# A new order for the first tiles and for the retention, with later requests for four weight blocks

## The edit

Four things are done.

- In the first stage ScalarE squares only tiles 0 to 4 before it evicts k; the squares of tiles 5 to 7 stand between the evictions of k, q and the first conformer block. That block's second half comes before the first chunk's v and g.
- In every stage k's second half is computed before the second conformer block's first half instead of after it, in banks 6 and 7. VectorE does the last two steps of q's second rotation earlier in chunk 3.
- The layer norm's mean goes to banks 6 and 7 and waits for the values of the last block, not for their squares.
- The requests for q, cf0, v and g stand behind the roots of x tiles 3, 4, 5 and 6; before they stood behind 1, 2, 3 and 4. That for cf1 stands behind tile 7.

```diff
 # tensor_prog: qk
-                b, free = banks.take(("qk",) + key, qk_act, key, 2)
+                b, free = banks.take(("qk",) + key, qk_act, key, 2, at=6 if (which, pt) == ("k", 1) else None)
 # tensor_prog: ret
                 for i in range(8):
+                    if i == 0 and s == 0:
+                        cf_front(s, 0, 1)
                     ret_vg(s, i)
-                    if i == 0:
+                    if i == 0 and s > 0:
                         cf_front(s, 0, 1)
-                        cf_front(s, 1, 0)
                     ret_scores(s, i)
                     if i == 0:
                         qk(s, "k", 1)
+                        cf_front(s, 1, 0)
 # tensor_prog: ln
-                    b, free = banks.take(("ln",) + key, ln_act if what == "m" else ln_dve, (s, "msq") if what == "m" else (s, "var"), 2)
+                    if what == "m":
+                        b, free = banks.take(("ln",) + key, ln_act, (s, "msq"), 2, at=6)
+                    else:
+                        b, free = banks.take(("ln",) + key, ln_dve, (s, "var"), 2)
...
-                        pe.wait_ge(cf_act, (s, 3, pt, "csq"))
+                        pe.wait_ge(cf_act, (s, 3, pt, "cb" if what == "m" else "csq"))
 # scalar_prog
-            for t in range(8):
+            for t in range(4):
                 square_x((0, "m", t))
-                if 1 <= t <= 4:
+                if t >= 1:
                     evict((0, "m", t - 1))
+            evict((0, "m", 3))
             for s in range(NS):
+                if s == 0:
+                    square_x((0, "m", 4))
                 qk(s, "k", 0)
                 if s == 0:
-                    evict((s, "m", 4))
+                    square_x((0, "m", 5))
+                    evict((0, "m", 4))
                 qk(s, "q", 0)
-                evict((s, "m", 6 if s > 0 else 5))
-                cf_front(s, 0, 0)
-                for t in range(7 if s > 0 else 6, 8):
-                    evict((s, "m", t))
+                if s == 0:
+                    square_x((0, "m", 6))
+                    evict((0, "m", 5))
+                    cf_front(s, 0, 0)
+                    square_x((0, "m", 7))
+                    for t in range(6, 8):
+                        evict((0, "m", t))
+                    cf_front(s, 0, 1)
+                else:
+                    evict((s, "m", 6))
+                    cf_front(s, 0, 0)
+                    evict((s, "m", 7))
                 for i in range(8):
                     ret_front(s, i)
                     if i == 0:
-                        cf_front(s, 0, 1)
+                        if s > 0:
+                            cf_front(s, 0, 1)
+                        qk(s, "k", 1)
                         cf_front(s, 1, 0)
-                        qk(s, "k", 1)
 # vector_prog
                 for i in range(8):
                     if i == 0:
                         cf_front(s, 0, 1)
-                        cf_front(s, 1, 0)
                     ret_front(s, i)
                     if i % 4 == 0:
                         decay(s, i // 4)
                     if i >= 1:
                         ret_gate(s, i - 1)
-                    if 1 <= i <= 5:
+                    if i == 3:
+                        sine(s, "q", 1)
+                        rotated(s, "q", 1)
+                    if i == 0:
+                        cf_front(s, 1, 0)
+                    elif i <= 5:
                         cf_front(s, (i + 2) // 2, i % 2)
...
-                    elif i == 3:
-                        sine(s, "q", 1)
-                        rotated(s, "q", 1)
 # pool_prog
             for t in range(8):
                 root_x((0, "m", t))
-                if t < 6:
+                if t in (0, 3, 4, 5, 6):
                     load_after(-1, 1)
```

## The computation

```python
h = rmsnorm(x, norm_mix_pre[l])
proj = h @ w_in[l]
(q, k, v, g_ret, sc_b, sc_c, sc_x, cf_a, cf_b, gate_logits) = jnp.split(proj, split_idx, axis=-1)
...
qh, kh = rotary(q), rotary(k) * (RET_QK_DIM ** -0.5)
o = head_groupnorm(retention_chunkwise(qh, kh, vh))      # 4 heads, chunks of 128 tokens
y_ret = (jax.nn.silu(g_ret) * o) @ w_ret_out[l]
y_sc = (sc_b * causal_dwconv(sc_c * sc_x, sc_conv_w[l])) @ w_sc_out[l]
c = causal_dwconv(cf_a * jax.nn.sigmoid(cf_b), cf_conv_w[l], cf_conv_b[l])   # 31 taps
y_cf = jax.nn.silu(layernorm(c, cf_ln_g[l], cf_ln_b[l])) @ w_cf_out[l]
merged = gates[:, :, 0] * y_ret + gates[:, :, 1] * y_sc + gates[:, :, 2] * y_cf
x = x + rmsnorm(merged @ w_o[l], norm_mix_post[l])
...
up = causal_dwconv(rmsnorm(x, norm_ffn_pre[l]) @ w_up[l], ffn_conv_w[l])
gate, val = jnp.split(up, 2, axis=-1)
x = x + rmsnorm((jax.nn.silu(gate) * val) @ w_down[l], norm_ffn_post[l])
```

## Baseline

| what | value |
|---|---|
| time, median of 3 | 2250.89 us (2249.1 to 2252.64) |
| the profiled execution's own time | 2249.81 us |
| span of its slowest core (core 6) | 2248.3 us |
| TensorE matmuls busy | 2140.1 us (95%) |
| VectorE, ScalarE, GpSimd busy | 57%, 38%, 24% |
| granted TensorE clock, mean of core 6 | 0.988 |
| chain that ended last | TensorE 85%, VectorE 7%, issue 3%, DMA 2%, ScalarE 1% |
| weight requests in the opening, k, q, cf0, v, g, cf1 | 13.80, 17.30, 19.70, 23.10, 30.78, 35.26 us |
| rate of the DMA in the first fortieth of the span | 186 GB/s |

### One profiled run, no edit

The page is one execution under the profiler, slowest core; times in us unless marked ns, Lnnn a source line. Parts: engine busy times, 40 slices in busy tenths (PEclk is TensorE's granted clock), DMA queues, the critical chain, the costliest instruction groups (busy, mean ns, idle before and its releaser), DMA issues.

```text
span 2248.3 us, 32305 instructions; the slowest of 8 cores (2237.1 to 2248.3 us)
## 1 busy us (share of the span) xinstructions
PE 2140.1 (95%) x11144; PEld 999.3 (44%) x11352; DVE 1281.5 (57%) x1876; ACT 858.0 (38%) x1305; POOL 548.3 (24%) x649
## 2 busy tenths in 40 slices
PE   3899999999999999999989999999999999999998
PEld 2444444444444444444444444444444444444443
DVE  2755447773474445777347354677635734468752
ACT  3352226442335223544234422444324442254431
POOL 1111015442211102444211110344421110034420
PEclk9999999999999999999999999999999999999999
DMA  8644345871155443785335534287503354329511
GB/s 186 135 88 75 69 78 96 143 119 29 38 119 93 74 75 57 136 136 99 108 105 120 103 64 79 42 154 125 106 1 82 91 98 85 72 54 162 104 29 57
DMA packets 56720, 206.92 MB, mean 92 GB/s; under 512 B 9584, under 2 KB 9712, under 8 KB 50416
## 3 DMA queue, kind: packets, MB, share of 16 engines
q0 software_dynamic: 31680, 148.91, 38.9%
q1 hardware_dynamic: 24880, 55.92, 9.0%
HBM read 319.68 MB, written 8.39 MB: 146 GB/s over the span
## 4 chain that ended last, share of the span: by engine, by line
PE 85%; DVE 7%; issue 3%; DMA 2%; ACT 1%; POOL 0%; SPq 0%; DVEq 0%; ACTq 0%; POOLq 0%
PE PS L646 25%; PE PS L597 14%; PE PS L695 13%; PE PS L516 7%; PE PS L609 7%; PE PS L551 5%; PE PS L625 4%; PE PS L566 2%; PE PS L394 2%; DMA X<-x 2%; PE PS L409 2%; PE PS L415 2%; PE PS L380 1%; PE PS L528 1%; DVE arena L924 1%
## 5 line engine op out<-in xcount | busy, mean ns | idle before, releaser
L646 PE MATMUL PS<-HT,RING 128*128 128x512 bf16 x2760 | 608.1, 379 | 15.4 <-ACT HT L748 5.1
L646 PEld LDWEIGHTS PS<-HT,RING 128*128 128x128 bf16 x2816 | 274.4, 98 | 342.4 <-issue 14.8
L597 PE MATMUL PS<-HT,RING 128*128 128x512 bf16 x1504 | 359.9, 379 | 1.7
L864 ACT ACTIVATE arena<-PS,PVt 128x1024 f32<-128x1024 f32 x176 | 195.7, 1114 | 298.0 <-PE PS L646 298.0
L695 PE MATMUL PS<-arena 128*128 128x512 bf16 x1376 | 304.7, 379 | 2.3 <-POOL arena L1348 0.6
L1168 DVE SCALAR_TENSOR_TENSOR arena<-PS,PVt,arena 128x1023 f32<-128x1023 f32 x176 | 225.7, 1282 | 119.8 <-ACT FH L866 71.7
L1348 POOL TENSOR_TENSOR arena<-arena 128x1024 bf16<-128x1024 f32 x88 | 206.9, 2351 | 347.0 <-DVE arena L1171 171.5
L1132 DVE SCALAR_TENSOR_TENSOR arena<-arena,PS 128x512 f32<-128x512 f32 x192 | 132.0, 687 | 254.8 <-PE PS L609 237.8
L854 ACT ACTIVATE arena<-PS 128x512 f32<-128x512 f32 x192 | 113.7, 596 | 357.1 <-PE PS L597 349.1
L1171 DVE SCALAR_TENSOR_TENSOR arena<-PS,PVt,arena 128x1022 f32<-128x1022 f32 x176 | 225.4, 1281 | 18.4
L1273 POOL DMA_DIRECT2D RING<-wst x176 | 100.7, 576 | 543.4 <-PE PS L609 463.4
(11 more groups left out here) (101 smaller groups left out, 2093.4 us busy)
## 6 DMA issues: line engine op xcount, KB each, us to landing
RING<-wst POOLq DMA_DIRECT2D x112, 512.0 KB, 7.7
RING<-wst POOLq DMA_DIRECT2D x32, 1152.0 KB, 10.2
arena<-wst POOLq DMA_DIRECT2D x44, 512.0 KB, 9.6
arena<-arena SPq DMA_DIRECT2D x256, 65.8 KB, 2.6
RING<-wst POOLq DMA_DIRECT2D x16, 1024.0 KB, 9.1
RING<-wst POOLq DMA_DIRECT2D x16, 768.0 KB, 15.2
X<-x SPq DMA_DIRECT2D x16, 512.0 KB, 4.6
arena<-arena SPq DMA_DIRECT2D x64, 128.0 KB, 2.3
```

Of the source, the lines that this page charges most:

```text
L597: t = pe.e.matmul(PS[:, b, :], lhsT=Wg[:, kc, br * 128:(br + 1) * 128], rhs=HT[:, kc, sl], start=kc == 0, stop=kc == 7)
L646: u = pe.e.matmul(PS[:, at[gv] + pt, :], lhsT=W[:, kc, gv * 128:(gv + 1) * 128], rhs=HT[:, kc, pt * 512:(pt + 1) * 512], start=kc == 0, st ...
L864: a = act.e.activation(out=ACC[j % 2][gv], in_=pair(("up",) + key), func=AF.Copy, scale=PV[:, l, c:c + 1])
```

## Expected

TensorE, busy for 95% of the span, was taken to bound the kernel. Terms of 7 + 17 + 4 + 5 = 33 us, 27 expected to survive, gave a likeliest time of 2224 us, between 2211 and 2240.

## Timing with the edit

Run time went down by 0.94%.

| | before | after |
|---|---|---|
| time, median of 4 | 2249.99 us (2248.79 to 2252.64) | 2229.61 us (2228.14 lowest) |
| median without the execution named below | 2249.99 us | 2229.03 us |
| ratio, 95% interval | | 0.9906 [0.9886, 0.9925] |
| the profiled execution's own time | 2249.81 us | 2229.03 us |
| span of its slowest core | 2248.3 us (core 6) | 2227.5 us (core 4) |

The change is worth 21.0 us.

The account below looks back on a forecast made before the run.

Parts of the forecast that it names:

- The stated sum: Whole kernel: gains of 7, 17, 4 and 5 us add to 33 us, 27 expected to survive as scores can meet unfinished rotation.
- The rotation's term: Retention, fifth chunk's scores: moving VectorE's last rotation ahead removes their wait and slow matmuls, 4.3 us per stage, 17 in all.
- 2 us of new wait: Retention, fifth chunk's output: state update, mask and decay move back on VectorE, costing about 2 us per stage.
- The opening's term: First stage's opening: k about 4 us earlier and TensorE's long stall shortened, v asked about 12 us later; 7 us gained.
- the long stall: Opening: TensorE idles 7.8 us as ScalarE reaches k's eviction only after the last x tile; expected to be shortened.
- The fear that v and g would land too late: Opening: v and g land after 60 us, stalling TensorE 10 us; with retention's gain lost, about 2258 us; chance of slower 0.03.
- k's term: k's second half, on its own banks ahead of the conformer block: removes 6.2 us less what scores lose, say 4 us.
- The norm's term: Layer norm: mean no longer waits for last copy (3.2 us in two stages) or squares; about 5 us gained.

## Looking back

### Why the forecast was right, and where its terms were off

The forecast was 2224 us, between 2211 and 2240; the kernel took 2229.61 us, some 21 us less than before. The direction and the range held. The stated sum (33 us, of which 27 were to survive) was too large. Of its four terms the two largest were sized from one core's rows, and k's was wrong in its place.

**Main cause.** The largest part of the gain is VectorE's last two steps of q's second rotation, moved ahead in chunk 3: alone they took the kernel from 2249.28 to 2238.05 us, 11.2 of the 21.0. The scores of chunk 4, the fifth, had waited 14.4 us in four stages for that rotation, and after 29 of the 32 stalls (four stages, eight cores) TensorE ran part of the next group at its lower clock. In the first stage of the slowest core 16 matmuls then took 6.30 us at a granted clock of 0.55, and 3.63 us at full clock.

**The rotation's term (forecast 17 us).** Right in mechanism, too large: 11.2 us timed alone, 9.4 us on the median core in the traces of before and after. The forecast counted per stage 3.6 us of wait removed, 2.7 us of slow work removed and 2 us of new wait. The two waits were about right (3.53 and 2.23 us in the mean of 32 stalls). The slow work was mis-sized: 2.7 us came from one group on the slowest core, the mean over 32 was 1.7 us, and only 1.0 us of it went. The forecast put the new wait at chunk 4's output and took the matmuls ahead of it at full clock, while it came one step earlier, at the scores, for the PSUM bank that chunk 3's state update reads, which now stands behind the rotation on VectorE. Behind that wait 15 of 32 groups of projections were still slow (one took 5.15 us at a clock of 0.69). With the second half of the scores in another bank all of them ran at full clock (3.63 us), the wait at the output was 1.27 to 1.65 us, and the profiled execution took 2222.23 in place of 2229.03 us.

**The opening's term (forecast 7 us).** Too large. It was to come from a start of k 4 us earlier, and the 30.8 us at which k started before was that of the slowest core; on the median core k's start moved from 28.6 to 27.9. And the long stall was exchanged: squaring the last tiles behind the evictions put the last one behind a tanh, and TensorE stood 3.99 and 1.75 us for it in place of 7.81, with slow matmuls behind. Up to the third chunk the latest core gained 4.1 us and the median core 1.7. That gain belongs to the later requests: putting the old ones back into the changed kernel cost 5.1 us, and the later requests alone in the kernel before brought the latest core to the third chunk at 82.7 us, against 82.8 with everything and 86.9 before. The new order of the tiles with the old requests reached it only at 87.9 us, no earlier than before. The fear that v and g would land too late was not idle: in the old order with the new requests TensorE waited 4.45 us for g's weights. In the changed kernel it doesn't wait for them.

**k's term (forecast 4 us).** About right in size, wrong in its place. The wait of 1.5 us per stage that the new place of k's second half removes did go, but in the second stage 1.57 us came back at the first chunk's g, in the last three 0.5 us at q's second half, each for a bank, and in the third the first chunk's scores met an unfinished rotation (up to 2.46 us). From the start of the stage to their third chunk the last three stages gained -0.3, -0.2 and +0.3 us. Undoing k's part nevertheless cost 4.8 us: about 2.5 us in the trace of the first stage, where k waited 1.4 to 1.6 us for the gate again and the second conformer block up to 2.55 us for its weights, and 3.4 us at the second stage's norm, where the shifted count let the norm's second pair collide with its first.

**The norm's term (forecast 5 us).** 5.8 us in the trace of the whole, near the 5 of the forecast, but 3.3 us alone: on its own it meets that collision, a wait of 2.18 us, and loses in the second stage what it gains there.

The four measured one by one (11.2, 5.1, 4.8, 3.3) add to 24.4 us and not to 21.0. Where the rest lies is not shown. Each is a difference of the slowest cores, and an opening repeats only to some 3 us: the third chunk began at 83.0, 85.3 and 85.8 us (medians) in three profiles with the same opening.

### What to carry to other kernels

Where one engine waits for a step of another engine's fixed order, see what stands between, and then follow the buffers: the work that is pushed back frees a bank too, and the next user of that bank takes over the wait. Banks handed out by a running count tie distant parts together, so a part's worth has to be measured in the final numbering. In an opening bound by transfers, ask late for what is used late: here x tiles asked for first were still delayed by weights asked for after them. And read a term that comes from one core's row on the other cores and in the other stages as well.

### What the runs showed of the hardware

A stall on TensorE can cost twice, by its wait and by a slow group behind it, and the second cost is not fixed by the stall's length. In these traces, with 16 projections of 512 columns behind the stall of the fifth chunk's scores (3.45 us from the first of them to the next output at full clock):

| idle before | kernels | at full clock | else |
|---|---|---|---|
| 2.85 to 3.87 us | rotation in its old place, three kernels | 10 of 96 | 4.65 to 6.31 us |
| 2.00 to 2.41 us | rotation moved, four kernels | 67 of 128 | 4.82 to 5.14 us |
| 1.27 to 1.65 us (at the output) | scores' second half in another bank | 32 of 32 | none |

So shortening a stall from 3.53 to 2.23 us (means) saved 2.3 us, and from there to 1.27 to 1.65 us at the output, with no slow group left, the kernel went from 2229.03 to 2222.23 us. What decides between the two outcomes at 2.00 to 2.41 us is open: one core had both, 2.25 us with a slow group in its first stage (5.15 us) and 2.30 us without in its second (3.61 us). Stalls between 1.65 and 2.00 us, and between 2.41 and 2.85 us, stood in none of these places.
